# Moving the S5 power tables from GpSimd to VectorE, interleaving the first dense weight pair, and shifting three smaller pieces of work

**Profile.** The page is one execution under the profiler, slowest core; times in us unless marked ns, Lnnn a source line. Parts: engine busy times, 40 slices in busy tenths (PEclk is TensorE's granted clock), DMA queues, the critical chain, the costliest instruction groups (busy, mean ns, idle before and its releaser), DMA issues.

```text
span 1760.4 us, 25575 instructions
## 1 busy us (share of the span) xinstructions
PE 1560.7 (89%) x10159; PEld 1235.4 (70%) x10161; DVE 1168.4 (66%) x1205; ACT 858.9 (49%) x833; POOL 260.1 (15%) x170
## 2 busy tenths in 40 slices
PE   6899888883979999788978999999999999999994
PEld 4676655662879998666956777777777777777773
DVE  2571283447885454555437888888788888888887
ACT  2531123211323333314237776776777776777773
POOL 0002251004999000000001000000000000000020
PEclk8899898996889999888978999999999999999997
DMA  9547584129533434256438999999999999999992
GB/s 271 169 139 231 203 275 144 48 85 346 190 120 120 166 122 168 62 202 207 174 136 304 328 364 323 378 325 388 355 338 375 327 376 320 382 340 365 375 331 86
DMA packets 230262, 438.31 MB, mean 249 GB/s; under 512 B 18837, under 2 KB 151718, under 8 KB 229800
## 3 DMA queue, kind: packets, MB, share of 16 engines
q1 hardware_dynamic: 213238, 404.71, 64.8%
q10 hardware_dynamic: 14226, 20.22, 3.3%
q0 software_dynamic: 2720, 12.26, 2.1%
HBM read 411.13 MB, written 26.02 MB: 248 GB/s over the span
## 4 chain that ended last, share of the span: by engine, by line
issue 47%; PE 34%; DVE 10%; DMA 3%; ACT 3%; POOL 1%; SPq 1%; POOLq 0%; ACTq 0%; DVEq 0%
PE PS L846 10%; PE PS L618 4%; PE PS L1006 3%; PE PS L655 2%; DVE arena L1583 2%; PE PS L811 2%; DVE ringr L1583 2%; DMA ring<-in_ada_w 2%; PE PS L731 2%; PE PS L567 2%; PE PS L700 1%; SPq L386 1%; DVE xr L1873 1%; DVE exact L1583 1%; PE PS L579 1%
## 5 line engine op out<-in xcount | busy, mean ns | idle before, releaser
L1099 PE MATMUL PS<-exact 128*112 128x512 f32 (+1 forms) x3360 | 760.5, 384 | 30.0 <-DVE exact L1583 29.8
L1099 PEld LDWEIGHTS PS<-exact 128*112 128x112 f32 x3360 | 563.5, 176 | 209.1 <-DVE exact L1583 39.6
L1583 DVE TENSOR_TENSOR exact<-arena,exact 128x2048 fp32r<-128x2048 f32 (+1 forms) x160 | 346.8, 2183 | 79.9 <-ACT exact L1510 78.9
L1510 ACT ACTIVATE exact<-arena 128x2048 fp32r<-128x2048 f32 (+1 forms) x160 | 292.8, 1834 | 128.8 <-PE PS L1099 128.7
L1583 DVE TENSOR_TENSOR exact<-ring,exact 128x2048 fp32r<-128x2048 f32 (+3 forms) x136 | 274.2, 2027 | 89.2 <-ACT exact L1510 66.2
L1510 ACT ACTIVATE exact<-ring 128x2048 fp32r<-128x2048 f32 (+2 forms) x128 | 217.2, 1711 | 58.3 <-PE PS L1099 58.2
L1583 DVE TENSOR_TENSOR ringr<-ring,exact 128x1024 fp32r<-128x1024 f32 (+1 forms) x68 | 117.2, 1730 | 84.1 <-ACT exact L1346 84.0
L846 PE MATMUL PS<-exact 128*128 128x320 f32 x704 | 124.3, 324 | 21.6 <-ACT exact L1346 10.1
L1346 ACT ACTIVATE exact<-ring 128x1024 fp32r<-128x1024 f32 (+1 forms) x68 | 70.4, 1036 | 126.3 <-PE PS L846 126.3
L846 PEld LDWEIGHTS PS<-exact 128*128 128x128 f32 x704 | 112.0, 198 | 25.8 <-ACT exact L1346 10.1
L2189 POOL TENSOR_TENSOR exact<-ring,exact 128x256 fp32r<-128x256 f32 x8 | 20.7, 2582 | 723.5 <-ACT exact L1510 723.5
(11 more groups left out here) (262 smaller groups left out, 1521.4 us busy)
## 6 DMA issues: line engine op xcount, KB each, us to landing
arena<-in_moe_w_in SPq DMA_DIRECT2D x80, 1024.0 KB, 7.1
ring<-in_ada_w SPq DMA_DIRECT2D x48, 1024.0 KB, 6.9
ring<-in_moe_w_in SPq DMA_DIRECT2D x48, 1024.0 KB, 7.1
arena<-in_moe_w_out SPq DMA_DIRECT2D x48, 1024.0 KB, 7.4
ring<-in_moe_w_out SPq DMA_DIRECT2D x32, 1024.0 KB, 7.5
arena<-in_moe_w_in SPq DMA_DIRECT2D x32, 768.0 KB, 6.1
ring<-in_moe_w_in SPq DMA_DIRECT2D x32, 768.0 KB, 4.9
ring<-in_ffn_w_in SPq DMA_DIRECT2D x22, 1024.0 KB, 5.1
```

Of the source, the lines that this page charges most:

```text
L1099: last = pe.matmul(out, a[x], w[y], start=first and m == 0, stop=end and m == 2)
L1510: A(wparts[0][:, j % HRING, 0:n], eslab(j)[:, 0:n], ACT.Copy).then_inc(sem("rounded"), 1)
L1583: return V.tensor_tensor(out, a, b, op)
```

**Old kernel.**

| | before |
|---|---|
| time, median of 3 (range) | 1761.17 us (1760.38 to 1762.71) |
| the profiled execution's own time | 1762.23 us |
| its span | 1760.4 us |
| granted TensorE clock, mean | 0.934 |
| busy, share of the span | PE 89%, PEld 70%, DVE 66%, ACT 49%, POOL 15% |

**Task.**

```
D_MODEL = 1024; SEQ = 256; DEC_BATCH = 8; DEC_SEQ = 8
D_FF = 2816; SSM_GROUPS = 64; SSM_STATE = 64; SSM_GROUP = 16

def _swiglu(h, w_in, w_out):                      # the dense layer
    g, u = jnp.split(h @ w_in, 2, axis=-1)
    return (jax.nn.silu(g) * u) @ w_out
...
# S5: x_t = lam * x_{t-1} + B u_t (complex, diagonal), y_t = Re(C x_t) + d * u_t
_, _, xs_re, xs_im = lax.associative_scan(_complex_affine_combine, (lam_re_t, lam_im_t, bu_re, bu_im), axis=0)
y = jnp.einsum('gcp,lbgp->blgc', c_re, xs_re) - jnp.einsum('gcp,lbgp->blgc', c_im, xs_im)
```

**Modification.**

- The tables are computed by VectorE instead of GpSimd, one part after each dense unit's other VectorE work (42 parts of one or two operations of 128x1024, then 14 rotation parts), units 0 to 55.
- The first two units go as one interleaved pair: both high x high, then both rest x high, then both high x rest; the weights' roundings and rests of both come before the split of the moving side.
- `toeplitz` moves from ahead of the last dense output unit to behind `turn_powers`, in the gap of the norm.
- In the S5 mixer `chunk_ends(1)` and `outputs(0)` stand earlier in TensorE's order, and `ends_read(1)` earlier in ScalarE's.
- In the first stage the small loads (S5 B, C and state, masks, router) are issued behind the first four HGRN weight slabs.
- GpSimd's `magk` product waits for the S5 norm's output.

```diff
             for sec in (1, 0, 2):
                 for j in range(4):
                     put(n, hw[:, :, sec * D + j * 256:sec * D + j * 256 + 256])
                     n += 1
+                if sec == 1:
+                    (the loads of ssm_b, ssm_c, state_ssm, level_masks, moe_w_router, moe_b_router, before ahead of this loop)
...
+            def first_pair():
+                for x, (w, z) in enumerate(((0, 0), (1, 0), (0, 1))):
+                    for m in range(2):
+                        n = in_slab(0, m)
+                        pe.wait_ge(sem("weights_rest" if w else "weights_rounded"), m + 1)
+                        for k in range(KT):
+                            if x == 0 and m == 0:
+                                normed(k)
+                            if z and k % 4 == 0:
+                                pe.wait_ge(sem("moving_rest"), k // 4 + 1)
+                            weights = half_slab(ringr, n, 0, KT)[:, k, :] if w else fhi[m][:, k, :]
+                            last = pe.matmul(PS[:, m, 0:T], weights, hparts[z][:, k, :], ...)
...
+            first_pair()
             for b, nt in enumerate(BLOCKS):
                 for t in range(8 * b, 8 * b + nt):
-                    gate_up(t, b)
+                    if t:
+                        gate_up(t, b)
...
-                    if b == 2 and dt == KT - 1:
-                        pe.wait_ge(sem("tables_ready"), 1)
-                        toeplitz()
...
+            pe.wait_ge(sem("tables_ready"), 1)
             turn_powers(range(0, 3))
             add_square(KT - 1, 7)
             turn_powers(range(3, 4 * (CH - 1)))
+            toeplitz(range(CH))
...
             chunk_ends(0)
+            chunk_ends(1)
             pe.wait_ge(sem("toep_read"), 2)
             rows5(16)
-            chunk_ends(1)
             rows5(17)
             turn5(16)
+            outputs(0)
             rows5(18)
             turn5(17)
-            outputs(0)
...
(VectorE)
+            def power_part(n):
+                which, part = divmod(n, 6)
+                j, x, out, sign = (which + 1, bexp, bpow, 1) if which < CH - 1 else (which - CH + 2, cct, cpow, -1)
+                lr, li = (bc(lam[j][a], 2, 32) for a in range(2))
+                xr, xi, o0_, o1_, ta, tb = (grouped(v) for v in (*x, *out[j], *ptmp))
+                if part == 0:
+                    tt(o0_, xr, lr, ALU.mult)
+                (parts 1 to 5: one such operation each; parts 3 and 5 are waited for)
+            def rotation_part(n):
+                (even n: four products of 32 x m, m up to 16; odd n: two sums)
             ffn_unit(0)
+            ffn_unit(1)
             shift = layer_mod(0, 3)
             (the split of the moving side)
-            ffn_unit(1)
             for b, nt in enumerate(BLOCKS):
                 for t in range(8 * b, 8 * b + nt):
-                    for m in range(2):
-                        if in_unit(t, m) + 2 < UNITS:
-                            ffn_unit(in_unit(t, m) + 2)
+                    ffn_unit(in_unit(t, 0) + 2)
+                    tables(in_unit(t, 0))
                     (up_psum, silu_ready, the product of the activations)
+                    ffn_unit(in_unit(t, 1) + 2)
                     (mid_rounded, the rest of the activations)
+                    tables(in_unit(t, 1))
                 for dt in range(KT):
                     (ffn_unit of u + 2, the residual of u)
+                    tables(u)
(GpSimd)
-            for j in range(1, CH):
-                times(bpow[j], bexp, j, 1)
-            for j in range(1, CH + 1):
-                times(cpow[j], cct, j, -1)
-            (the rotations)
-            pool.sem_inc(sem("tables_ready"), 1)
             pool.wait_ge(sem("bpow_psum"), 4 * (CH - 1))
+            pool.wait_ge(sem("h_ready"), 3 * KT)
             tt(magk, ...)
```

More of the change, by code:

```diff
@@ L403, in _ @@
                 put(j, ada[:, 0:KT, j * 256:j * 256 + 256])
[L404 to L412, removed]
             hw = I["hgrn_w_in"].rearrange("l (k p) n -> p (l k) n", p=P)
@@ L418, in _ @@
                     n += 1
+                if sec == 1:
+                    for a, nm in enumerate(("ssm_b_re", "ssm_b_im")):
+                        load(bnat[a], I[nm].rearrange("l (g u) s c -> (u s) (l g) c", u=2), "ld_bc")
+                    for a, nm in enumerate(("ssm_c_re", "ssm_c_im")):
+                        load(cnat[a], I[nm].rearrange("l (k g) c s -> (g c) (l k) s", g=8), "ld_bc")
+                    for a, nm in enumerate(("state_ssm_re", "state_ssm_im")):
+                        load(x0n[a], I[nm].rearrange("l (i b) (g u) s -> (b g) (l i) (u s)", u=2, i=2), "ld_bc")
+                    load(gtmp[:], I["level_masks"], "ld_late")
+                    load(wr, I["moe_w_router"].rearrange("l (k p) e -> p (l k) e", p=P), "ld_late")
+                    load(br[:], I["moe_b_router"], "ld_late")
             for what, n in mixed.items():
@@ L826, in slab_begun @@
                 started[0] = n + 1
+            def first_pair():
[9 more added lines that the diff above has]
+                            weights = half_slab(ringr, n, 0, KT)[:, k, :] if w else fhi[m][:, k, :]
+                            last = pe.matmul(PS[:, m, 0:T], weights, hparts[z][:, k, :], start=(x == 0 and k == 0),
+                                             stop=(x == 2 and k == KT - 1), skip_group_check=True)
+                            if x == 0 and m == 0 and k == 0:
+                                slab_begun(last, n)
+                        if x == 2:
+                            last.then_inc(sem("up_psum" if m else "gate_psum"), 1)
             def three_passes(out, u, n, sub, nk, moving, begins, block_end=None):
@@ L832, in three_passes @@
                     pe.wait_ge(sem("mid_rounded"), block_end - 1)
-                for x, (w, z) in enumerate(((0, 0), (0, 1), (1, 0)) if u else ((0, 0), (1, 0), (0, 1))):
+                for x, (w, z) in enumerate(((0, 0), (0, 1), (1, 0))):
                     if w:
                         pe.wait_ge(sem("weights_rest"), u + 1)
-                    if z and u == 0:
-                        pe.wait_ge(sem("moving_rest"), 2)
                     if z and block_end:
@@ L840, in three_passes @@
                     for k in range(nk):
-                        if u == 0 and x == 0:
-                            normed(k)
                         if block_end and x == 0 and k == nk - 1:
@@ L849, in three_passes @@
                             slab_begun(last, n)
-                    if u and z:
+                    if z:
                         last.then_inc(sem("ffn_hi_used"), 1)
@@ L862, in gate_up, with toeplitz @@
                                  begins=(t % 2 == 0 and m == 0)).then_inc(sem("gate_psum" if m == 0 else "up_psum"), 1)
-            def toeplitz():
-                for j in range(CH):
+            def toeplitz(js):
+                for j in js:
                     for k in range(KT):
@@ L1328, in _ @@
             rooted(5)
[L1329 to L1334, removed]
             def ffn_round(u, n, sub, nk):
@@ L1341, in ffn_round @@
                     act.wait_ge(sem("weights_rest"), u - 1)
[L1342 to L1345, removed]
+                if u in (2, 3):
+                    act.wait_ge(sem("up_psum" if u == 3 else "gate_psum"), 1)
+                if u > 3:
+                    act.wait_ge(sem("ffn_hi_used"), u - 3)
                 A(fhi[u % 2][:, 0:nk, :], half_slab(ring, n, sub, nk), ACT.Copy).then_inc(sem("weights_rounded"), 1)
@@ L1360, in _ @@
                 ffn_unit(u)
+            shift = layer_mod(0, 3)
+            for k in range(KT):
+                act.wait_ge(sem("scaled"), KT * (norms[0] - 1) + k + 1)
+                if k % 4 == 0:
+                    A(hparts[0][:, k:k + 4, NP:], hT[:, k:k + 4, NP:], ACT.Copy)
+                A(hparts[0][:, k, 0:NP], hT[:, k, 0:NP], ACT.Identity, bias=shift[:, k, 0:1]).then_inc(sem("h_ready"), 1)
             act.sem_inc(sem("y_free"), 1)
@@ L1434, in _ @@
                     .then_inc(sem("toep_read"), 1)
+            ends_read(1)
             mod_copy(16, 6)
-            ends_read(1)
             mod_copy(17, 6)
@@ L1864, in ffn_unit, with grouped @@
                     ffn_rest(u, out_slab(b, dt), dt % 2, BLOCKS[b])
+            def grouped(x):
+                return x.rearrange("p k (j c) -> p (k j) c", c=32)
+            def power_part(n):
[5 more added lines that the diff above has]
+                    tt(o0_, xr, lr, ALU.mult)
+                elif part == 1:
+                    tt(ta, xi, li, ALU.mult)
+                elif part == 2:
+                    tt(o1_, xi, lr, ALU.mult)
+                elif part == 3:
+                    step(tt(tb, xr, li, ALU.mult))
+                elif part == 4:
+                    tt(o0_, o0_, ta, ALU.subtract if sign > 0 else ALU.add)
+                else:
+                    step(tt(o1_, o1_, tb, ALU.add if sign > 0 else ALU.subtract))
@@ new lines, in _ @@
```

(41 more changed lines are left out.)

**Predicted.** VectorE, slowed while GpSimd makes tables, bounds the dense layer until TensorE does from 527 us. Terms: 35 - 3 + 12.4 - 4 + 5 = 45 us saved, 1716 us, leaning to 1715; 8 in 10 between 1702 and 1732.

**Effect.** New time over old: 0.9722, so faster.

| | before | after |
|---|---|---|
| time, median | 1761.94 us (4 runs, 1760.38 to 1766.59) | 1715.9 us (4 runs, 1706.53 to 1717.93) |
| ratio, 95% interval (a fifth run of the changed kernel, 1712.19 us, is in it) | | 0.9722 (0.9687 to 0.9756) |
| the profiled execution's own time | 1762.23 us | 1706.53 us, the fastest of the runs |
| its span | 1760.4 us | 1704.7 us |
| granted TensorE clock, mean | 0.934 | 0.947 |

What follows compares the result with a forecast made beforehand.

Steps and rivals of the forecast that it cites:

- The main mechanism: Dense layer: VectorE's weight rest takes 2452 ns while GpSimd makes the tables, 1264 ns once it is idle; 35 us saved.
- The steady part of the dense layer: Dense layer up to 527 us: two units done at 429 us, 17.3 more at 3.6 us, ending at 492; 35 us saved.
- The two regimes of the prediction: Dense layer: VectorE sets the pace while GpSimd makes the tables; from 527 us TensorE does, 3.6 us a unit.
- The table work on VectorE: Dense units: tables cost VectorE about 1.25 us a unit; 3 us taken off for tight parts and block ends.
- The rival: Dense layer: some 80 us of table work on VectorE delays rests one for one, about 1789 us; chance of slower 0.02.
- The move of the inner-chunk matrices: End of dense layer: 12.4 us leave the path; 6 come back behind the norm, about 2 of these returned.
- the quieter norm and the new S5 order: S5 norm and mixer: return about 2 of the 6 us that come back, through fewer waits on adaLN slabs.
- The small loads: First stage: the first HGRN slab no longer stands behind them; 5 of the 6.8 us waited are saved.

**Why the prediction was right.**

The forecast was 1715 us, and 1715.9 us were measured. The main mechanism held: GpSimd's table work had slowed VectorE, and with it gone TensorE sets the pace. That the number came out within 1 us is luck in part. Its terms were off in both directions and made up for each other, and a second comparison of the same two kernels gave 53.9 us instead of 46.

**The main cause: the tables left GpSimd, and VectorE got its speed back.** Put into the kernel before by itself, the move of the tables to VectorE took the time from 1765.62 to 1725.42 us, 39.8 us of it in the dense layer; with the tables put back on GpSimd in the changed kernel and nothing else, it took 42.7 us more (1711.74 to 1754.4 us), 35.1 us of it in the dense layer. With GpSimd at the tables a 128x1024 weight rest takes 2452 ns on VectorE in the mean of 430 to 560 us (2501 ns with the new first pair), with the tables on VectorE 1222 ns. The 128x256 steps of the first split go from some 2.2 us each to 0.4 us. In the kernel before the two engines kept step there:

```profile
418.43 8.87 POOL L2189 TENSOR_TENSOR arena<-arena,modst 128x1024 f32<-128x1024 f32 x4 [102.43 <-ACT exact L1334]
421.35 2.13 DVE L1583 TENSOR_TENSOR xr<-xh,exact 128x256 fp32r<-128x256 f32 x1
423.40 9.14 DVE L1873 SCALAR_TENSOR_TENSOR xr<-xh,modst,exact 128x256 fp32r<-128x256 f32 x4
427.38 4.88 POOL L2189 TENSOR_TENSOR arena<-arena 128x1024 f32<-128x1024 f32 x2
432.34 8.12 POOL L2189 TENSOR_TENSOR arena<-arena,modst 128x1024 f32<-128x1024 f32 x4
434.51 8.71 DVE L1873 SCALAR_TENSOR_TENSOR xr<-xh,modst,exact 128x256 fp32r<-128x256 f32 x4
```

In the changed kernel four such steps take 1.66 us:

```profile
415.77 1.66 DVE L1944 SCALAR_TENSOR_TENSOR xr<-xh,modst,exact 128x256 fp32r<-128x256 f32 x4
```

From 418.4 to 445.4 us GpSimd ran twelve products, one each 2.25 us, and from 419.3 to 443.2 us VectorE ran eleven operations, one each 2.18 us. So the ten short operations of the first split took 21.9 us (421.35 to 443.2) in such company, and 3.9 us without it (415.4 to 419.4): each waits for about one long GpSimd operation.

**Which operations suffer can be read from their operands.** With GpSimd at work the product of the activations with one operand in PSUM takes 475 ns, alone 486 ns; the 128x320 rest with both inputs in SBUF takes 2202 ns instead of 484 ns. This agrees with the Trainium skill, SBUF — State Buffer, section Who interferes with whom: a VectorE instruction with two SBUF inputs contends with a GpSimd instruction that reads SBUF, one with at most one SBUF input, outside the two-port modes, doesn't, and of two that contend the one that comes later is blocked for a whole instruction.

**Not the DMA traffic.** The same stretch carries the 11 MB of zeros that are written to `y_rows` in DRAM for the experts, which could have explained slow SBUF operations. The changed kernel carries them as well: in it DMA moves 386 GB/s from 420 to 450 us, and the weight rest there takes 1.22 to 1.23 us. The Trainium skill, SBUF — State Buffer, section SBUF: two separate sides, has engines and DMA on separate ports; the trace agrees.

**The steady part of the dense layer was forecast too small.** The prediction put 35 us as saved up to the point, 527 us in the kernel before, from which TensorE sets the pace there, and nothing behind it. Counted from the norm, the changed kernel is 35.2 us ahead at the end of the first block's gate and up units, 40.0 us at that point, and 42.2 us at the end of the second block's. Up to the point three sizes account for the 5 us above 35: the third unit starts 2.7 us earlier than put (426.3 in the time of the kernel before, where 429 was put); a unit of 24 matmuls takes 3.53 us (568 matmuls in 83.48 us) and not 3.6, which makes 1.2 us; and 19 units were done at the point and not 19.3, another 1.2 us. The 2.2 us behind it the prediction didn't have. The 74.46 us for 496 matmuls that it took as TensorE's pace include a start below the full clock (granted clock 0.58 from 527.3 to 531 us); at 0.147 us each they take 72.9. And at the next block end TensorE stood for 1.18 us before and stands for 0.62 now.

The two regimes of the prediction also don't part where GpSimd ends. It was still busy with the rotations, operations of 128x512 and less, up to 572 us, while TensorE multiplied without a wait from 530 on and a weight rest took 1534 ns. It was the train of 128x1024 products up to 527 us that cost time.

**The table work on VectorE costs TensorE nothing.** The prediction took off 3 us for it and the block ends. TensorE is busy for 20.00 of 20 us in the stretches between the block ends, its waits for VectorE's weight and activation rests from 395 to 700 us come to 1.6 us in all, and they stand at the block ends. VectorE has 14 to 19 us of work in 20 while the tables last and does it while TensorE multiplies. The rival (80 us of table work delaying the rests one for one, 1789 us) did not happen: the table work is 68 us, and VectorE, with it, still waited 24.6 us for ScalarE's weight roundings between 420 and 660 us, so it was ahead of them.

**The move of the inner-chunk matrices was overrated.** The matrices took 12.4 us of the path. 6 of them were forecast to come back, and 2 of these to be returned by the quieter norm and the new S5 order, so 8.4 to stay. The runs show none. The dense layer got 14.6 us shorter at its end, more than the matrices' 12.4, since the output unit behind them had run its 18 matmuls in 4.90 us at the low clock, and they take 2.65 us now. But the matrices end 20 us behind the last dense residual where the norm is through in 12, so the S5 mixer's first chunk products start 11 us later (20.4 instead of 9.4 us behind that residual), and they take 7.1 us at the low clock (granted clock 0.50 from 680 to 695 us) where they took 4.85 at the full one. Put back ahead of the last dense output unit in the changed kernel, they made the dense layer 13.7 us longer and the stretch behind it 13.9 us shorter, 1711.05 us in all. The quieter norm and the new S5 order may bring something: with the matrices at their old place, the stretch from the last dense residual to the experts' norm takes 170.3 us, where the kernel before takes 174.8. That is 4.5 us in one run each, and this stretch varies by 4.7 us between kernels with the same instructions in it. One part can be read: the four 128x256 scale operations of the norm took 5.03 us beside GpSimd's `magk` product and take 1.67 us now. The rest is not separated, and the two were not run apart.

**The small loads.** 5 of the 6.8 us waited were forecast; 4.2 us are gained up to the dense norm in the two traces. With the loads alone put back, the first HGRN matmul starts at 47.9 us instead of between 43.1 and 45.2, and the dense norm comes 2.1 or 1.0 us later, depending on the run that it is set against. The same instructions need 406.2 to 409.0 us up to there, and 414.5 in one run. So the wait came off as forecast, but how much of it reaches the end isn't resolved.

**The interleaved first pair** was not priced by itself in the prediction. It is worth 3.0 us in the dense layer (255.37 us without it, 252.2 to 252.4 with it). The medians differ by 5.4 us, the rest of it in stretches that the pair doesn't touch.

**How the errors cancelled.** Of the terms that were forecast, the dense layer brought 42.7 us (39.8 for the tables, 3.0 for the pair) where 35 less 3 was put; the matrices with the norm and the S5 order brought 4.6 us in the first pair of traces (14.6 less 10.0) where 8.4 was put; and the loads at most 4.2 where 5 was put. The sum by measured parts: 43 us for the dense layer, up to 4 for the loads, up to 4.5 for the S5 order and the quiet norm, none for the matrices, so 43 to 51.5 us; measured were 46 us in one comparison and 53.9 us in the other. What makes one and the same kernel take 1706.5 to 1717.9 us stays open; the traces of two of its runs differ by less than a microsecond up to the experts' norm and by 4.0 us behind it. The stretch behind it takes 861.5 us in two of the eight traces and 864.9 to 865.8 us in the other six, and which of the two doesn't go by the kernel.

**What to carry to other kernels.**

When an engine off the critical path works beside VectorE, compare the mean duration of one VectorE form in a stretch with and in a stretch without it, before counting its work as free. Here 151 us of GpSimd products, themselves off the path, cost about 40 us, and the same work as 68 us on the busy VectorE, cut into pieces of 1.2 to 2.5 us behind each unit, cost TensorE at most 1.6 us of waits. Work moved into a gap gains only if the gap is longer than the work and the engine's next work doesn't wait behind it: ask which instruction comes next on that engine, not whether the engine was idle.

**What the runs showed of the hardware.**

VectorE operations with two SBUF inputs are slowed by GpSimd by about one GpSimd operation each, whatever their own length: 128x1024 from 1.22 to between 2.45 and 2.99 us, 128x320 from 0.48 to 2.20 us, 128x256 from 0.41 to 2.2 us. So of the forms measured the short ones lose most for their length, and a long train of them beside long GpSimd operations, as in the first split (3.9 us of work in 21.9), was the worst case here. An operation with one operand in PSUM lost nothing (475 ns beside GpSimd, 486 without).

`toeplitz`, in the trace 512 matmuls of 128x32 with a weight load each, stops three times for 1.5 to 2.7 us with nothing to wait for in the profile, in both places and in every kernel of this study. The stops stand 128 matmuls apart, 256 instructions with the weight loads, and from 666 to 680 us of the changed kernel the only DMA traffic is four packets, 0.07 MB, on the queue that the profile calls instruction, three of them within 1 us ahead of a stop. That fits the loading of the program itself; no run varied it.

The granted clock is 0.50 from 675 us on, while the matrices still run, and low for most of the stretch behind them (busy us of the engines, granted clock, DMA; 680 to 700 us of the changed kernel):

```profile
680.00:700.00 20.00, 17.55 (x288) 14.38 (x284) 11.80 (x30) 4.43 (x11) 0.00 (x0) 0.56 0.18 56
```

0.56 is close to the low level of 1.2 GHz. That the stops cause it is not shown: with the matrices at their old place the clock was back at 1.00 from 675 to 685 us and fell to 0.59, 0.50 and 0.54 in the next three stretches of 5 us, during the chunk products, with no matrices near. The same 128 chunk matmuls take 7.11 us there and 4.78 us later in the same kernel, at 735 us:

```profile
678.82 7.11 PE PS L935 x128
...
735.11 4.78 PE PS L935 x128
```
